# Turning each attention head's output two steps earlier, and each pair's output one step earlier

## The edit

The h turn of head h, and VectorE's reading of it, go from step 14 + 8h to step 12 + 8h. The o turns go from steps 24 and 26 (and every 16 later) to steps 23 and 25. On ScalarE `move_out` in step 11 + 8h goes behind the p reads and the exponential of that step. In TensorE's order the h turn goes ahead of the step's `attend`; the steps 12 + 8h have no `attend`. The loop has one step fewer (behind step 66 it holds only the last turns and parts of the output projection), and the second such part goes from step 71 to step 69.

```diff
-O_AT = 24
-H_AT = 14
+O_AT = 23
-LAST_STEP = STEPS + 11
+LAST_STEP = STEPS + 10
...
-        if n >= H_AT and (n - H_AT) % TB == 0 and n < STEPS + H_AT:
-            fills.append((n, "h", (n - H_AT) // TB, None, None))
+        if n >= 12 and (n - 12) % TB == 0 and n < STEPS + 12:
+            fills.append((n, "h", (n - 12) // TB, None, None))
...
-                    if n == STEPS + 7:
+                    if n == STEPS + 5:
                         out_part(0, 0, [1], 0)
...
                     for f in range(PT):
-                        if FILLS[f][0] == n and FILLS[f][1] == "p":
+                        if FILLS[f][0] == n and FILLS[f][1] in "ph":
                             turn(f)
                     for k, (at_step, _) in enumerate(ATTENDS):
                         if (n - at_step) % TB == 0 and 0 <= n - at_step < STEPS:
                             attend((n - at_step) // TB, k)
                     for f in range(PT):
-                        if FILLS[f][0] == n and FILLS[f][1] in "ho":
+                        if FILLS[f][0] == n and FILLS[f][1] == "o":
                             turn(f)
...
-                    if n >= 11 and (n - 11) % TB == 0 and n < STEPS + 11:
-                        move_out((n - 11) // TB)
                     for f in range(PT):
                         if FILLS[f][0] == n and FILLS[f][1] == "p":
                             read_turn(f)
                     if n < STEPS:
                         exps(n)
+                    if n >= 11 and (n - 11) % TB == 0:
+                        move_out((n - 11) // TB)
...
-                    if n >= H_AT and (n - H_AT) % TB == 0 and n < STEPS + H_AT:
-                        read_out((n - H_AT) // TB)
+                    if n >= 12 and (n - 12) % TB == 0:
+                        read_out((n - 12) // TB)
```

## The program it belongs to

```python
DILATED_PATTERNS = ((128, 1), (512, 4), (2048, 16))
for layer in range(DEPTH):
    q = _rope(_rmsnorm(q, q_norm_gain[layer]), cos, sin)
    k = _rope(_rmsnorm(k, k_norm_gain[layer]), cos, sin)
    # per pattern: scores = q k^T / 8 in its band; p = softmax; o = p v
    # the three outputs are weighted by their softmax denominators
    attn = _dilated_attention(q, k, v).reshape(b, s, ATTN_WIDTH)
    mix = jnp.concatenate([attn, u], axis=-1)   # u: the convolution channels
    x = x + mix @ w_out[layer]
```

## Baseline

| | before |
|---|---|
| median of three (lowest to highest), us | 2441.22 (2441.12 to 2444.2) |
| the profiled execution's own time, us | 2444.2 |
| its span in the profile, us | 2441.7 |
| granted TensorE clock, mean | 0.999 |
| TensorE, matmuls, busy | 2391.9 us (98%) |
| VectorE busy | 1579.8 us (65%) |
| ScalarE busy | 801.7 us (33%) |
| GpSimd busy | 160.1 us (7%) |

### Profiler output for the unedited kernel

One profiled execution on the slowest core, in us unless ns is written; L12 is line 12 of the kernel. 1 busy time (PEld: TensorE's weight loads), 2 busy tenths in 40 slices (PEclk: granted clock), 3 DMA queues, 4 the chain that ended last, 5 costly groups with the idle time before them and its releaser, 6 DMA issues.

```text
span 2441.7 us, 30567 instructions
## 1 busy us (share of the span) xinstructions
PE 2391.9 (98%) x11672; PEld 1948.1 (80%) x11672; DVE 1579.8 (65%) x1511; ACT 801.7 (33%) x1066; POOL 160.1 (7%) x57
## 2 busy tenths in 40 slices
PE   7999999999999999999999999999999999999999
PEld 6888777888888888888778887778888888888887
DVE  5999885666555555555749998846655555555555
ACT  4322674432222222222332227744322222222221
POOL 0222001100000000000103110011000000000000
PEclk9999999999999999999999999999999999999999
DMA  4324530111111111111112254301211111111111
GB/s 152 94 78 118 132 88 27 52 44 59 45 52 52 52 43 52 43 52 43 43 35 78 78 144 107 79 18 44 69 44 52 34 52 52 52 43 51 43 51 69
DMA packets 46674, 153.42 MB, mean 63 GB/s; under 512 B 7424, under 2 KB 10112, under 8 KB 46592
## 3 DMA queue, kind: packets, MB, share of 16 engines
q1 hardware_dynamic: 45728, 149.93, 21.1%
q10 hardware_dynamic: 864, 2.36, 0.2%
HBM read 131.02 MB, written 21.23 MB: 62 GB/s over the span
## 4 chain that ended last, share of the span: by engine, by line
PE 88%; issue 5%; DVE 3%; ACT 2%; POOLq 0%; DMA 0%; DVEq 0%; POOL 0%; SPq 0%; ACTq 0%
PE mm L437 59%; PE aux L437 20%; PE aux L592 3%; PE aux L573 2%; PE mm L549 2%; PE aux L464 1%; DVE sc L1245 1%; DVE y L1119 1%; ACT sc L869 0%; PE aux L473 0%; DMA x<-xT 0%; DVE x_lo L1256 0%; POOLq L1422 0%; DVE x_lo L1061 0%; PE aux L530 0%
## 5 line engine op out<-in xcount | busy, mean ns | idle before, releaser
L437 PE MATMUL mm<-x_hi,w_hi 128*128 128x512 f32 x1952 | 609.8, 394 | 16.2 <-DVE x_lo L1061 11.6
L437 PE MATMUL mm<-x_hi,w_lo 128*128 128x512 f32 x1952 | 605.1, 391 | 0.0
L437 PE MATMUL mm<-x_lo,w_hi 128*128 128x512 f32 x1952 | 604.7, 391 | 0.0
L437 PEld LDWEIGHTS mm<-x_hi,w_hi 128*128 128x128 f32 x1952 | 364.3, 188 | 95.9 <-issue 11.8
L437 PEld LDWEIGHTS mm<-x_lo,w_hi 128*128 128x128 f32 x1952 | 367.3, 188 | 79.7
L437 PEld LDWEIGHTS mm<-x_hi,w_lo 128*128 128x128 f32 x1952 | 367.3, 188 | 79.0
L736 ACT ACTIVATE w_hi<-w_raw 128x1024 fp32r<-128x1024 f32 x154 | 161.9, 1058 | 654.7 <-PE mm L437 458.1
L1119 DVE SCALAR_TENSOR_TENSOR y<-u_pad,cpar,y 128x1024 f32<-128x1024 f32 x240 | 313.3, 1339 | 3.4 <-ACT y L789 2.6
L1055 DVE TENSOR_TENSOR x<-x,aux 128x1024 f32<-128x1024 f32 x176 | 214.9, 1221 | 120.4 <-PE aux L437 109.9
L1049 DVE TENSOR_TENSOR w_lo<-w_raw,w_hi 128x1024 fp32r<-128x1024 f32 x154 | 192.5, 1256 | 55.9 <-ACT w_hi L736 51.6
L1067 DVE TENSOR_TENSOR uv<-mm,rinv 128x1024 f32<-128x1024 f32 x44 | 53.9, 1225 | 220.0 <-PE mm L437 219.8
(11 more groups left out here) (185 smaller groups left out, 2881.2 us busy)
## 6 DMA issues: line engine op xcount, KB each, us to landing
w_raw<-weights SPq DMA_DIRECT2D x188, 512.0 KB, 3.6
qk_scratch<-m SPq DMA_DIRECT2D x64, 128.0 KB, 2.1
qk_scratch<-o SPq DMA_DIRECT2D x64, 128.0 KB, 2.1
x_hi<-qk_scratch SPq DMA_DIRECT2D x32, 256.0 KB, 6.3
q_first<-qk_scratch SPq DMA_DIRECT2D x8, 512.0 KB, 4.7
k_hh_first<-qk_scratch SPq DMA_DIRECT2D x16, 256.0 KB, 6.2
k_ll_first<-qk_scratch SPq DMA_DIRECT2D x16, 256.0 KB, 6.7
x_hi<-qk_scratch SPq DMA_DIRECT2D x8, 512.0 KB, 4.4
```

Source lines behind the costliest of these rows:

```text
L437: last = pe.matmul(acc[:, cols], a, b[:, cols], start=start and n == 0, stop=stop and n == 2)
```

## Timing with the edit

Change in run time: +1.2%.

| | before | after |
|---|---|---|
| median, us | 2441.35 | 2470.73 |
| lowest to highest, us | 2441.12 to 2444.2 | 2468.65 to 2471.75 |
| ratio to before (95% interval) | | 1.0116 (1.0099 to 1.0134) |
| span of the profiled execution, us | 2441.7 | 2467.8 |
| granted TensorE clock, mean | 0.999 | 0.993 |

The kernel is 29 us slower.

The account below looks back on a forecast made before the run. TensorE was taken to bound the attention stage, but not alone. From 2441 us, adding 15 for 14 head turns and 3 for 6 pair turns and taking off 5 for slack regained gave 2454 us, range 2436 to 2468.

Parts of the forecast that it names:

- where and why TensorE would stand: 1024-key step: TensorE stands from 328.64 to 330.3 for the head's move behind the exponential; eight transposes begin 1.9 us later.
- what of it is given back: Two steps on: the 0.55 us of head transposes and about 0.2 us of wait for a bank VectorE was reading.
- 330.3 + 0.55 + 0.90: 1024-key step: end of the head's move, then four head transposes (0.55 us), then the next scores (0.90 us).
- net price per head: Step loop, each turn of a head's output: about +1.1 us net, 15 us for 14.
- slack regained: Whole kernel: some 5 us taken off the forecast time.
- VectorE's two waits around its reading of the head: Waits of 0.73 and 0.32 us before and behind the reading vanish, but VectorE then waits for the later scores.
- the pair turns: Steps with 768 and 896 keys: VectorE's x_lo waits, perhaps +1 us, bank wait of 0.94 us shrinks; 0.5 us each, 3 us.

## Looking back

### Why the direction was right and the size less than half of what was measured

The forecast was 2454 us, in a range up to 2468; the kernel before took 2441.35 us and the one after 2470.73. So 13 us of loss were forecast and 29 measured.

**The main cause.** The change puts ScalarE's copy of a finished head behind the exponential of 1024 keys and TensorE's transposes of that copy only one step later. TensorE stood 28.2 us in 14 such waits in the profiled execution. With the copy alone put back ahead of the exponential, and all else as changed, the kernel took 2444.53 us instead of 2470.73. Of these 26.2 us, 13.65 are the price of the lower clock: with 12 extra transposes, whose result is overwritten, put into each of the 14 gaps, the waits ended on the same copy, the clock stayed at 1.00 in the attention steps, and the kernel took 2457.08 us. The other 12.6 us (2457.08 - 2444.53) are the standing as such, 0.9 us for each of 14 heads. The last 3 us of the 29 are left with the copy back in its place, from the earlier turns of heads and pairs.

**Right: where and why TensorE would stand, and what of it is given back.** The forecast was that TensorE stands from the end of two transposes to the end of the copy, 1.66 us, and that the eight transposes behind come 1.9 us later (its own terms, 330.3 + 0.55 + 0.90, give 331.75 and so 1.8 us). In the trace the gap is 1.79 us where it was forecast, but 2.63 us in two steps and 1.65 us in one step of each layer that follow pair turns, and the eight transposes come 1.65 us later, counted from VectorE's 1024-key mask. The net price per head was put at 1.1 us; from one 1024-key mask to the next, where a head turn alone lay between them and the clock was 1.00, the time grew from 16.49 to 17.62 us, +1.13. Before, the copy itself had held nothing up, as ScalarE stood idle 0.77 us behind it.

**Missing: the clock.** This is the step that failed. The sum took every duration behind the gap from rows at a granted clock of 1.00, and had no term for the clock and no rival with it. But those rows had waits of TensorE of 0.9 us and less in them; a new one of 1.7 us was forecast, and its effect on the clock was not asked. The kernel before already had one such fall in its own trace, where the last interval of the second layer took 17.53 us at 0.90 instead of 16.54. In the trace after, TensorE was busy 0.97 us in the 4 us ahead, then ran at half the clock (0.50 to 0.51) for some 3 us, with eight transposes taking 1.86 us at 316.97, where such a group had taken 1.06 us before. Of the three falls in each layer this is the shortest; the other two begin while TensorE still stands (0.78 at 354 us, 0.50 from 355) and last nearly 7 us. The Trainium skill, page "TensorE: Matmul & The Clock Gate", section "HAM oscillation — how this bites in real kernels", describes a kernel whose bursts of matmuls each start at half clock behind a wait; its waits are longer ones, for DMA. The trace agrees that a fall can come back behind each wait, and has it behind waits of 2.63 us and less: with the gaps filled, six such falls went and 13.65 us with them.

Which gaps are followed by a fall is not settled by their length. All of 2.63 us and more were, in this kernel and in the one with the head turn alone moved. Those of 1.79 us were not in the profiled execution of the kernel after, but two in each layer were with the head turn alone moved. One of 1.65 us near the end of each layer was, where TensorE had just waited 0.43 to 0.44 us for VectorE's mask and 0.39 us for a read of ScalarE's.

**Wrong and small: slack regained.** The forecast took 5 us off for waits that would shrink. Without the clock the change costs 2457.08 - 2441.58 = 15.5 us, where the forecast's terms were 15 for the heads, 3 for the pairs and 5 off, 13 in all. Taken from the intervals at full clock, the heads cost 14.4 us and the pairs 1.0 (with the price of a pair from the run that moved pairs alone), which makes the 15.5 with nothing taken off. VectorE's two waits around its reading of the head (0.73 and 0.32 us) were said to vanish; they moved with the turn and are 0.81 and 0.32 us.

**Partly right: the pair turns.** Put at 0.5 us each, 3 in all. With the pair turns alone moved the kernel took 2446.71 us, +5.1 us. At full clock the intervals give 2.3 of these, and not evenly: two pairs of each layer cost 1.1 us each (19.24 to 20.35 us), as VectorE waits 2.17 us for ScalarE's second read, which stands behind the 896-key exponential (1.47 us before), the end of each layer costs 0.7 us, and the third pair gains 1.75 us, most likely by missing a collision with GpSimd (below). The rest of the 5.1 us goes with executions at a lower mean clock (0.997 to 0.998 in those of 2448.88 us and more).

**The sum.** With a term for the clock the forecast would have been 2454 + 13.65 = 2467.7 us. The 3 us that then lack are the 5 taken off for slack, less the 2.6 us that the pair and head terms had too much, and the rounding of the sum.

With the head turn early and the pair turns back where they were, it took 2467.21 us, +25.6; with the copy late and everything else as before, 2445.83 us, +3.9; with the head turn early, the pair turns moved and the copy ahead of the exponential, 2444.53 us, +2.9. So neither the late copy nor the early turn costs much alone. Together they cost 25.6 us, and 29 with the pair turns.

### What to carry to other kernels

When an operation is moved closer behind its producer, look up what stands ahead of the producer in its own engine's queue at that moment, in the longest step of the cycle: here a copy of 0.57 us waited behind an exponential of 1.15 us. If the engine that would wait is TensorE, price the gap twice, once for its length and once for what follows it at half clock; here the two were about equal (12.6 and 13.65 us). A run with matmuls in the gap whose result is overwritten separates them without touching a dependence.

### What the hardware showed unexpectedly

**The clock fell around every gap of 2.63 us, and with part of the gap filled it did not.** Filled with 1.53 us of transposes, and with 1.07 us still empty, the clock stayed at 1.00 through all intervals of both layers. Falls behind shorter waits (1.79 us with the head turn alone moved, 0.84 us in the kernel before) were there too.

**VectorE stood still for a GpSimd addition.** In the kernel before, GpSimd's last addition of the convolution sum fell on the third pair's x_lo. The timeline of the kernel before:

```profile
375.80 2.36 POOL L1438 TENSOR_TENSOR u_pad<-u_pad,y 128x1024 f32<-128x1024 f32 x1 [55.47 <-DVE y L1119]
...
376.06 2.65 DVE L1256 TENSOR_TENSOR x_lo<-rinv,x_hi 128x512 fp32r<-128x512 f32 x1 [0.34 <-ACT rinv L887]
```

With the pair turns alone moved:

```profile
376.76 0.69 DVE L1256 TENSOR_TENSOR x_lo<-rinv,x_hi 128x512 fp32r<-128x512 f32 x1 [0.87 <-ACT rinv L887]
...
379.33 2.37 POOL L1438 TENSOR_TENSOR u_pad<-u_pad,y 128x1024 f32<-128x1024 f32 x1 [58.51 <-DVE y L1119]
```

The same subtraction took 2.65 us with GpSimd's addition begun 0.26 us ahead of it, and 0.69 us without. It ended 0.55 us behind the addition's end (378.16), so it seems to have stood for nearly all of it. In both layers it was so (2.64 us in the second), and in every kernel here: the three with the pair turns in their old steps took 2.64 to 2.66 us for this subtraction, the four with them moved 0.69 us. The Trainium skill, page "SBUF — State Buffer", section "Who interferes with whom", says that a VectorE instruction with two SBUF inputs and a GpSimd instruction that reads SBUF contend for a shared port, and that the one issued first keeps the other out; the rows of the kernel before agree. No run here moved GpSimd's addition alone. That the gain of 1.75 us per layer comes from it is read from the intervals and from the 1.96 us that the subtraction is shorter.
